# Adding the attention masks and the neighbourhood bias on VectorE, in the pass that takes the row maximum, instead of by TensorE matmuls

## What was changed

Matmuls that add the causal mask, the selection mask, the neighbourhood limits and the position bias are dropped. The forgetting bias `csT` is still added by a matmul. VectorE adds a mask tile to the scores in PSUM, in place, with `tensor_tensor_reduce`, and takes the maximum in the same instruction. A neighbourhood item masks only its first 256 columns, so its other 256 go through a `reduce_max` first, whose result seeds the other. For the first two kinds the mask covers the whole width. The neighbourhood queries are transposed by a matmul with a flipping matrix, so that they have the bias's reversed order, and are scaled by 1/8 as they are copied; the outputs are turned back by the same matrix. GpSimd adds the limits to the 16 bias tiles before the stage.

```diff
-    add("causal", np.where(i[None, :] > i[:, None], NEG, 0.0))
+    add("causal", np.concatenate([np.zeros((P, P)), np.where(i[None, :] > i[:, None], NEG, 0.0)], 1))
-    add("flip8", 8.0 * np.kron(np.eye(2), np.eye(64)[::-1]))
+    add("flip", np.kron(np.eye(2), np.eye(64)[::-1]))
-    add("window", np.tile(np.where(ok, 0.0, NEG), (2, 1)))
+    add("window", np.tile(np.where(ok, 0.0, NEG)[::-1], (2, 1)))
...
 def softmax_items():
-                    adds = [(ident, cc("causal"), b * P, P),
-                            (ident[0:HF, h:h + 1].broadcast_to([HF, P]), csT[:, 0:n], 0, n)]
+                    adds = [(ident[0:HF, h:h + 1].broadcast_to([HF, P]), csT[:, 0:n], 0, n)]
+                                      mask=cc("causal")[:, (NB - 1 - b) * P:],
...
-                                      adds=[(ident, score_add[:, b, 0:n], 0, n)], n=n,
+                                      adds=[], n=n, mask=score_add[:, b, 0:n],
 def near_items():
-                                      adds=[(cc("flip8"), near_bias[2 * h + b], 0, SEQ), (ident, cc("window").unsqueeze(1).broadcast_to([P, 4, 64]), 0, SEQ)],
-                                      n=2 * SEQ,
+                                      adds=[], n=2 * SEQ, mask=near_bias[2 * h + b],
 # GpSimd, behind the modulation products of the context's feed-forward
+                    if ph["x"] is C:
+                        pool.wait_ge(sem("near_in"), 16 * 32)
+                        for tile in near_bias:
+                            o = tile.rearrange("p (k c) -> p k c", k=4)
+                            nc.gpsimd.tensor_tensor(o, o, cc("window").unsqueeze(1).broadcast_to([P, 4, 64]), ALU.add
+                                                    ).then_inc(sem("near_ready"), 1)
 # TensorE, turn(..., flipped=4) for the neighbourhood queries and outputs
-                        i = nc.tensor.transpose(ps[0:w, bank, (m % 2) * SEQ + b * P:(m % 2) * SEQ + (b + 1) * P], src, ident)
+                        o = ps[0:w, bank, (m % 2) * SEQ + b * P:(m % 2) * SEQ + (b + 1) * P]
+                        i = mm(o, src, cc("flip")) if m < flipped else nc.tensor.transpose(o, src, ident)
...
-                    pe.wait_ge(sem("near_in"), 16 * 32)
                     run_items(near_items(), (), pool_step)
 # ScalarE, exps: scale=SCALE, and 1.0 for the neighbourhood items
 # the copies of the turned queries multiply by SCALE
+            def copy(o, x, by):
+                return V.tensor_copy(o, x) if by == 1.0 else V.tensor_scalar(o, x, by, None, ALU.mult)
 # VectorE, run_items
-                        link(V.reduce_max(mx[:, n:n + 1], ps[:, n % 2, 0:items[n]["n"]], AX_X))
-                        V.tensor_scalar(nmx[:, n:n + 1], mx[:, n:n + 1], -SCALE, None, ALU.mult).then_inc(sem("item_max"), 1)
+                        mask, w, most = items[n]["mask"], items[n]["n"], LOWEST
+                        if mask.shape[-1] < w:
+                            most = mx[:, 32 + n:33 + n]
+                            link(V.reduce_max(most, ps[:, n % 2, mask.shape[-1]:w], AX_X))
+                        S = ps[:, n % 2, 0:mask.shape[-1]]
+                        link(V.tensor_tensor_reduce(out=S, in0=S, in1=mask, scale=1.0, scalar=most, op0=ALU.add, op1=ALU.max,
+                                                    accum_out=mx[:, n:n + 1]))
+                        V.tensor_scalar(nmx[:, n:n + 1], mx[:, n:n + 1], -scale, None, ALU.mult).then_inc(sem("item_max"), 1)
...
                 elif kind == "near":
+                    dve.wait_ge(sem("near_ready"), 16)
```

More of the change, by code:

```diff
@@ L29 @@
 NEG = -1e30
+LOWEST = -3e38
 UNIT = 2048
@@ L138, in program @@
         cond = sb("cond", [P, DC, 2])
+        maxima = sb("maxima", [P, 64])
         def cc(name, rows=P):
@@ L313, in program @@
                 phase("near")
-                phase("turn", src=[[work[:, 2048 + b * 512 + k * P:2048 + b * 512 + (k + 1) * P] for b in range(NB)]
-                                   for k in range(4)])
+                phase("turn", flipped=4, src=[[work[:, 2048 + b * 512 + k * P:2048 + b * 512 + (k + 1) * P] for b in range(NB)]
+                                              for k in range(4)])
                 wo = t["even_w_out_2"][0]
@@ L375, in turned_copier, with copy_turned @@
         def turned_copier(eng, take, copy, read, turned="heads_turned"):
-            def copy_turned(src, odd, first=0):
+            def copy_turned(src, odd, first=0, scaled=0):
                 behind = 0
@@ L385, in copy_turned @@
                             rows = blocks[0].shape[-1]
-                            i = copy(TT[0:rows, first + m + j, :], ps[0:rows, (m // 2) % 4, j * SEQ:(j + 1) * SEQ])
+                            i = copy(TT[0:rows, first + m + j, :], ps[0:rows, (m // 2) % 4, j * SEQ:(j + 1) * SEQ],
+                                     SCALE if m < scaled else 1.0)
                         i.then_inc(sem(read), 1)
@@ L486, in program @@
         KV = small[:, 0:256].rearrange("p (b n) -> p b n", b=NB)
-        mx, nmx, rsum = small[:, 256:288], small[:, 288:320], small[:, 320:352]
+        mx, nmx, rsum = maxima[:], small[:, 288:320], small[:, 320:352]
         rinv = small[:, 352:384]
@@ L758, in three, with turn @@
                 return mm(o, lh, wl, False, last)
-            def turn(chunks, done, freed, at_4=lambda: None, behind=lambda: None):
+            def turn(chunks, done, freed, at_4=lambda: None, behind=lambda: None, flipped=0):
                 for m, blocks in enumerate(chunks):
@@ L1048, in _ @@
                 elif kind == "turn":
-                    turn(ph["src"], "turned", ("turned_read", "turned_read"))
+                    turn(ph["src"], "turned", ("turned_read", "turned_read"), flipped=ph.get("flipped", 0))
                 elif kind == "ffn":
@@ L1119, in _ @@
                     take("group_read")
-                    turn(near_chunks(), "heads_turned", ("heads_read_dve", "heads_read_act"), lambda: take("group_read"), first_average)
+                    turn(near_chunks(), "heads_turned", ("heads_read_dve", "heads_read_act"), lambda: take("group_read"), first_average,
+                         flipped=4)
                 elif kind == "near":
-                    pe.wait_ge(sem("near_in"), 16 * 32)
                     run_items(near_items(), (), pool_step)
@@ L1184, in _ @@
             A = nc.scalar.activation
-            copy_turned = turned_copier(act, take, lambda o, x: A(o, x, ACT.Copy), "heads_read_act")
-            copy_rest = turned_copier(act, take, lambda o, x: A(o, x, ACT.Copy), "rest_read", "rest_turned")
+            copy_turned = turned_copier(act, take, lambda o, x, by: A(o, x, ACT.Copy, scale=by), "heads_read_act")
+            copy_rest = turned_copier(act, take, lambda o, x, by: A(o, x, ACT.Copy, scale=by), "rest_read", "rest_turned")
             def hi_of_turned(dst, done, wait):
@@ L1199, in turn_dst, with exps @@
                 return [(blocks[0].shape[-1], tile[0:blocks[0].shape[-1], m, :]) for m, blocks in enumerate(src)]
-            def exps(items, between=lambda n: beside.item(n)):
+            def exps(items, between=lambda n: beside.item(n), scale=SCALE):
                 for n, it in enumerate(items):
@@ L1205, in exps @@
                         take("item_turned")
-                    A(prob[n % 2][:, 0:it["n"]], ps[:, n % 2, 0:it["n"]], ACT.Exp, bias=nmx[:, n:n + 1], scale=SCALE,
+                    A(prob[n % 2][:, 0:it["n"]], ps[:, n % 2, 0:it["n"]], ACT.Exp, bias=nmx[:, n:n + 1], scale=scale,
                       accum_out=rsum[:, n:n + 1]).then_inc(sem("item_exp"), 1)
@@ L1367, in pool_step @@
                             A(HThi[:, 4 + (n - 3) // 2, :], pool_out[(n - 3) // 2 % 2], ACT.Copy).then_inc(sem("pool_hi"), 1)
-                    exps(near_items(), pool_step)
+                    exps(near_items(), pool_step, 1.0)
                 elif kind == "near_turn":
-                    copy_turned(near_chunks(), 1)
+                    copy_turned(near_chunks(), 1, scaled=4)
                 elif kind == "index":
@@ L1437, in lo_of_turned, with run_items @@
                     i.then_inc(sem("turned_read"), 1)
-            copy_turned = turned_copier(dve, take, V.tensor_copy, "heads_read_dve")
+            def copy(o, x, by):
+                return V.tensor_copy(o, x) if by == 1.0 else V.tensor_scalar(o, x, by, None, ALU.mult)
+            copy_turned = turned_copier(dve, take, copy, "heads_read_dve")
             pv_seen = [0]
-            def run_items(items, ys, between=lambda n: beside.item(n)):
+            def run_items(items, ys, between=lambda n: beside.item(n), scale=SCALE):
                 N = len(items)
@@ L1780, in _ @@
                 elif kind == "near_turn":
-                    copy_turned(near_chunks(), 0)
+                    copy_turned(near_chunks(), 0, scaled=4)
                     take("pooled")
@@ L1801, in pool_step @@
                                             ALU.subtract).then_inc(sem("pool_split"), 1)
```

(2 more changed lines are left out.)

## What the kernel has to compute

```python
def forgetting_attention(q, k, v, f_logit):              # 6 heads of 64, two layers
    c = cumsum(log_sigmoid(f_logit))
    s = einsum('bqhd,bkhd->bhqk', q, k) * scale
    p = softmax(where(causal, s + c[..., q] - c[..., k], -inf))
    return einsum('bhqk,bkhd->bqhd', p, v)

def dsa_attention(q, k, v, iq, ik, iw):                  # 5 heads, two layers
    ...                                                  # sel: the 64 best keys of each query
    p = softmax(where(valid, q @ k_sel * scale, -inf))
    return einsum('bqhk,bqkd->bqhd', p, v_sel)

def neighbourhood_attention(q, k, v, k_ctx, v_ctx, rpb): # 8 heads, one layer
    s_win = einsum('brqhd,brkwhd->bhrqkw', qg, k_blk) * scale + bias      # bias gathered from rpb
    s_win = where(col_ok, s_win, NEG_INF)                                 # 16 columns of a grid row of 64
    s_ctx = einsum('brqhd,bchd->bhrqc', qg, k_ctx) * scale
    p = softmax(concatenate([s_win, s_ctx]))
    return p_win @ v_blk + p_ctx @ v_ctx
```

## Where the time went without the edit

| | |
|---|---|
| time, median of three runs | 2757.62 us (2756.71 to 2760.93) |
| the profiled execution | 2763.68 us, span 2761.8 us |
| PE busy | 2593.4 us, 94% |
| PEld busy | 2114.5 us, 77% |
| DVE busy | 1599.4 us, 58% |
| ACT busy | 1172.6 us, 42% |
| POOL busy | 1328.2 us, 48% |
| chain that ended last | PE 84%, DVE 7%, ACT 4%, DMA 3% |
| line 836 (the added masks and biases) in that chain | 2% of the span |

### Profiler output for the unedited kernel

The page is one execution under the profiler, slowest core; times in us unless marked ns, Lnnn a source line. Parts: engine busy times, 40 slices in busy tenths (PEclk is TensorE's granted clock), DMA queues, the critical chain, the costliest instruction groups (busy, mean ns, idle before and its releaser), DMA issues.

```text
span 2761.8 us, 32725 instructions
## 1 busy us (share of the span) xinstructions
PE 2593.4 (94%) x11957; PEld 2114.5 (77%) x11957; DVE 1599.4 (58%) x1619; ACT 1172.6 (42%) x1354; POOL 1328.2 (48%) x675
## 2 busy tenths in 40 slices
PE   7998998899999899889989999999989999999998
PEld 6887766788788676678878877787678878878786
DVE  5766345666666634566656664654466566555554
ACT  4435344444444534444444343345243453453443
POOL 5992110499897211039969969910049159100000
PEclk9999999999999999899999999999999999998999
DMA  7764223576576432258757869945057567553553
GB/s 240 228 213 143 93 88 108 175 227 225 186 234 199 142 98 86 83 186 267 261 192 256 264 144 249 262 132 188 15 164 260 188 207 261 184 167 107 166 191 107
DMA packets 312483, 496.06 MB, mean 180 GB/s; under 512 B 14479, under 2 KB 221611, under 8 KB 312267
## 3 DMA queue, kind: packets, MB, share of 16 engines
q1 hardware_dynamic: 289306, 412.48, 46.2%
q0 software_dynamic: 22800, 81.35, 10.3%
q10 hardware_dynamic: 288, 1.05, 0.1%
HBM read 493.77 MB, written 1.05 MB: 179 GB/s over the span
## 4 chain that ended last, share of the span: by engine, by line
PE 84%; DVE 7%; ACT 4%; DMA 3%; issue 1%; DVEq 1%; ACTq 0%; SPq 0%; PEldq 0%
PE ps L752 79%; DMA raw<-in_ffn_w_dram 3%; DVE wlo L434 2%; PE ps L836 2%; PE ps L957 2%; ACT whi L421 1%; DVE HTlo L1564 1%; PE ps L843 1%; DVEq L354 0%; DVE arena L1558 0%; PE ps L771 0%; PE ps L928 0%; DVE HTlo L1435 0%; ACT work L1230 0%; ACT L1391 0%
## 5 line engine op out<-in xcount | busy, mean ns | idle before, releaser
L434 DVE TENSOR_TENSOR wlo<-raw,whi 128x2048 fp32r<-128x2048 f32 (+5 forms) x405 | 1076.8, 2661 | 554.6 <-ACT whi L421 552.5
L752 PE MATMUL ps<-whi,HThi 128*128 128x512 f32 (+2 forms) x2360 | 956.8, 405 | 64.4 <-ACT arena L1221 20.2
L421 ACT ACTIVATE whi<-raw 128x2048 fp32r<-128x2048 f32 (+4 forms) x405 | 753.0, 1861 | 501.0 <-PE ps L752 427.2
L752 PE MATMUL ps<-wlo,HThi 128*128 128x512 f32 (+2 forms) x2360 | 931.0, 394 | 0.0
L752 PE MATMUL ps<-whi,HTlo 128*128 128x512 f32 (+2 forms) x2360 | 930.4, 394 | 0.0
L752 PEld LDWEIGHTS ps<-whi,HThi 128*128 128x128 f32 x2360 | 452.7, 192 | 168.1 <-issue 26.9
L752 PEld LDWEIGHTS ps<-wlo,HThi 128*128 128x128 f32 x2360 | 451.4, 191 | 96.7
L752 PEld LDWEIGHTS ps<-whi,HTlo 128*128 128x128 f32 x2360 | 453.1, 192 | 85.5
L690 POOL TENSOR_TENSOR arena<-arena 128x1024 f32<-128x1024 f32 (+1 forms) x170 | 484.6, 2851 | 9.7
L680 POOL TENSOR_TENSOR arena<-arena,cond 128x1024 f32<-128x1024 f32 x184 | 462.9, 2521 | 31.4 <-DMA arena<-in_mod_w_dram 23.8
L665 POOL DMA_DIRECT2D arena<-in_mod_w_dram x144 | 113.6, 789 | 495.7 <-DVEq L354 410.2
(11 more groups left out here) (197 smaller groups left out, 1694.4 us busy)
## 6 DMA issues: line engine op xcount, KB each, us to landing
raw<-in_ffn_w_dram SPq DMA_DIRECT2D x330, 512.0 KB, 4.6
raw<-in_w_ffn_gu_dram SPq DMA_DIRECT2D x176, 512.0 KB, 4.7
arena<-in_mod_w_dram POOLq DMA_DIRECT2D x144, 512.0 KB, 5.0
raw<-in_w_ffn_down_dram SPq DMA_DIRECT2D x88, 512.0 KB, 4.4
raw<-in_w_in_dram SPq DMA_DIRECT2D x40, 1024.0 KB, 5.0
raw<-in_even_w_in_dram SPq DMA_DIRECT2D x12, 1024.0 KB, 5.0
raw<-in_conv_w_in_dram SPq DMA_DIRECT2D x12, 1024.0 KB, 5.1
raw<-in_w_out_dram SPq DMA_DIRECT2D x8, 1024.0 KB, 5.0
```

The source lines that it names most:

```text
L421: i = nc.scalar.activation(whi[0:rows, r, a:b], raw[0:rows, r, a:b], ACT.Copy)
L434: i = nc.vector.tensor_tensor(wlo[0:rows, r, a:b], raw[0:rows, r, a:b], whi[0:rows, r, a:b].bitcast(F32), ALU.subtract)
L752: return nc.tensor.matmul(o, lhsT, rhs, start=first, stop=last)
```

## Timing with the edit

Run time went down by 1.2%.

The changed kernel takes 2725.44 us (2722.63 to 2728.01) against 2759.27 us for the kernel before, measured beside it: ratio 0.9877, 95% interval 0.9858 to 0.9897. That is 33.8 us less, with an interval of 28 to 39 us.

What follows compares the result with a forecast made beforehand. TensorE was taken to bound the kernel where the change acts. Removing 20.6 and 17.0 us (37.6), less about 1 us for flips and 0.2 us of latency, nets about 36 us: 2722 us, range 2714 to 2736.

Steps and rivals of the forecast that it cites:

- TensorE bounds the kernel there: Softmax items of both blocks: the chain of waits stays on TensorE from item to item, added masks being part of it.
- No transfer of weights is in the chain of these stages: Stages where the change acts: the weights and their splits were said to have slack; no size given.
- The softmax stages of the first block lose 20.6 us: Per layer, twelve forgetting items lose 5.0 us and five selected items 5.3 us; two layers give 20.6 us.
- A neighbourhood item loses 1.06 us, 17.0 in all: Neighbourhood stage: each of 16 items loses 1.06 us of added masks, 17.0 us together.
- the last item's latency: Neighbourhood stage: only the last item shows VectorE's longer latency, 0.2 us more.
- Sixteen flips cost about 1 us: Neighbourhood turning: sixteen flips cost a product (0.21 us) instead of a transpose (0.15 us), giving back about 1 us.
- VectorE's longer work is hidden: Neighbourhood item: VectorE's passes, scaling and exponential take some 1.9 us within TensorE's 2.69 us of other work, 0.8 us spare.
- The way to a slower kernel: Add with maximum several times slower, or TensorE waiting 1.3 us more on 60 items: about 2800 us; slower had chance 0.04.

## Looking back

### Why the prediction was right, and which of its terms were off

The main cause: the matmuls that added masks and biases took time of TensorE, which sets the pace of these stages, and the same adds on VectorE run while TensorE does other matmuls. With the matmuls put back and VectorE's adds left in, the kernel took 1.0008 (0.9987 to 1.0028) of the time before; without them 0.9877 (0.9858 to 0.9897). The forecast was 2722 us, about 36 us less; measured were 2725.4 us, 33.8 less.

1. **TensorE bounds the kernel there.** Right. In the kernel before the chain goes from item to item on TensorE alone. In the changed one it leaves TensorE twice in each layer of the first block, for ScalarE's copy of a projection, and once at the second neighbourhood item, and TensorE itself waited 0.2 to 0.5 us there. No transfer of weights is in the chain of these stages, as the prediction had said.

2. **The softmax stages of the first block lose 20.6 us (0.42 us for each 128-column mask, 0.63 for each of 256).** Mis-sized: from the first to the last exponential a layer fell from 66.0 to 57.8 us, 16.4 us in both layers. The step that failed is taking a mask's stretch of the chain as what its removal gives back. The twelve forgetting items of a layer did lose about 0.4 us each. But in a pair of selected items, 0.42 and 0.63 us left the chain while the transposes behind the scores rose by 0.15 us each (0.22 to 0.37, 0.11 to 0.26), so the pair fell by 0.74 us instead of 1.05. One pair in a layer fell by 0.3 us less still, 5.40 us instead of 5.11, as TensorE then waited for ScalarE's copy. The change from the score products, of 64 contracted rows, to matmuls of 128 rows costs TensorE about 0.15 us; it had been counted in the mask's stretch, and fell to the transposes when the mask was gone. In the forgetting items the order of rows went from 64, 128, 6, 128 to 64, 6, 128, one change fewer, so there it went with the mask.

3. **A neighbourhood item loses 1.06 us, 17.0 in all.** Too small by the same cause with the other sign. The adds stood between two products of 64 rows, so they took two changes with them. The one into the adds was within their 1.06 us; the one back had been counted in the products, which fell from 1.47 + 0.63 to 1.90 us, by 0.20. So an item fell from 3.75 to 2.49 us, by 1.26, and 16 of them would have given 20.2. The stage fell by 19.3 us, as the changed kernel let TensorE wait 0.46 us at the second item and showed 0.3 us more of the last item's latency (0.2 was forecast). Reordering the kernel before so that both 64-row products stand together, with the same matmuls, took a steady item from 3.75 to 3.40 us. The Trainium skill states: "Mode switching requires drain: Changing tiling mode (not just tile) drains the TensorE" (TensorEngine Tiling (Array Packing), section Key Properties). The traces agree with it if matmuls of 64 and of 128 rows count as two modes, which no run here shows by itself: at a change behind matmuls of 256 columns the next weight load started after 0.33 us of idle time, behind matmuls of 64 columns after 0.07, and the chain paid 0.15 us into 128 rows and 0.20 us back.

4. **Sixteen flips cost about 1 us.** Near in its sum, not in its terms. It took 0.42 us for two products and halved it, but a float32 product shows as two instructions, so 0.42 us was the price of one, with a change of shape in it. Measured was 0.26 us for a flip (eight in 2.05 us) against 0.13 for a transpose of the kernel before (24 in 3.04 us). The turning ahead of the stage rose from 3.91 to 4.66 us. Behind the stage only four of the eight flips are in the chain, which rose from 0.64 to 1.14 us; together 1.3 us.

5. **VectorE's longer work is hidden, with 0.8 us to spare in a neighbourhood item.** Hidden it was, but the margin was too large. The maximum and the add took 0.42 and 0.49 us, and an accumulator read of 0.14 us came behind, which the sum lacked; the Trainium skill describes that pair ("an op that also writes out its accumulator is two instructions", VectorE: DVE Perf Modes, section Two Vector instructions with no wait between them), and the trace agrees. TensorE's other work is 0.59 + 1.90 = 2.49 us where 2.69 was counted. From the start of the reduction to the end of the exponential's accumulator read the changed kernel's trace has 2.0 us (1941.74 to 1943.74), and the transposes start at 1944.04, so 0.3 us is spare. The forecast weighed this latency alone; VectorE's copies and splits also fill it, and it was idle for only 0.27 us in an item with a pooling split. With one more plain pass of 0.69 us per item the stage grew by 5.9 us and its chain went over to VectorE's instructions one behind the other, while the softmax layers, with 0.3 to 0.4 us more per item, grew by only 0.3 us each.

6. **The way to a slower kernel**, VectorE making TensorE wait by 1.3 us at each item, did not come about: the add with maximum ran at nearly the pace of a plain pass, 0.49 us for 256 columns against 0.42.

The errors in 2 and 3 partly cancelled: 4.2 us less than forecast in one (20.6 to 16.4), 2.3 us more in the other (17.0 to 19.3). So the total came within 4 us of the forecast although its larger term was a quarter too large: that closeness is in part luck. By the stages the gain is 8.2 + 8.2 + 19.3 - 1.3 = 34.4 us, close to the 33.8 of the medians. The two halves made alone gave ratios of 0.9915 (masks of the first block) and 0.9927 (neighbourhood part); each interval is wide, but in the trace of each half its own stages have the times of the whole change, 57.8 and 40.1 us between exponentials.

### What to carry to other kernels

Where the chain stays on one engine, moving work to an engine with room pays what the first engine's sequence gets shorter, as long as the other's latency fits in what the first has to do meanwhile; work out that margin with the sequence after the change, not before it, and with all that the other engine does in it. Read the price of a removed instruction with its neighbours: if the shape of the weights changes around it, the cost of the change can go with it, stay behind, or go twice. Matmuls of the same number of contracted rows belong next to each other; by that alone a neighbourhood item, whose products have 256 columns, fell by 0.35 us with no work removed.

### What the runs showed of the hardware

- At a change between matmuls of 64 and of 128 contracted rows, in float32, the next weight load started after 0.33 us of idle time where the matmuls before it had 256 columns, and after 0.07 us behind products of 64 columns. The chain paid about 0.15 us for a change from 64 to 128 rows (the transposes took 0.59 us behind it and 0.44 without it) and 0.20 us for one back.
- VectorE's add with maximum, in place in PSUM with a mask from SBUF, took 0.49 us for 256 columns and 0.14 us for its accumulator read, against 0.42 us for a plain maximum of the same width. In the first block, where its seed is a constant, it took 0.43 us for 256 columns and 0.30 for 128.
